# Hybrid decoder step: another way to load and spread the norm's weight row, with turns of the identity ahead of the first token tile

## The diff under test

The weight row of the norm is loaded as a single row of 1024 values, first of all loads, in place of a load that wrote it to all 128 partitions between token tiles 1 and 2. GpSimd writes a row of ones. TensorE multiplies ones by the weight row in two halves of 512, and VectorE copies the two results from PSUM to all partitions of `g_row`. Then, once the constants have landed, TensorE turns the identity 16 times into a bank that nobody reads at that time, and only then turns the parameter rows (`par`) as before.

```diff
+WARM = 16
...
-        ("pro", ["par", "lbm", "lbd0", "lbd1", "lbs", "lbr", "lb", "oml", "noml", "mean"] + per_tile(["xn"], ["lo_a", "lo_b"])
+        ("pro", ["g0", "g1", "par", "lbm", "lbd0", "lbd1", "lbs", "lbr", "lb", "oml", "noml", "mean"] + per_tile(["xn"], ["lo_a", "lo_b"])
...
+        ones = sb("ones", [1, P], where=area)
...
+            sp.dma_start(g_row[0:1, :], norm_in).then_inc(g_loaded, 16)
             load_tokens(0)
             sp.dma_start(ident[:], c_ident).then_inc(consts_loaded, 16)
             sp.dma_start(rows[0:16, :], lb_logits.rearrange("l (h p) -> (l h) p", p=P)).then_inc(consts_loaded, 16)
             sp.dma_start(rows[16:17, :], a_gnorm).then_inc(consts_loaded, 16)
             load_tokens(1)
-            sp.dma_start(g_row[:], norm_in.to_broadcast([P, D])).then_inc(g_loaded, 16)
             load_tokens(2)
...
+            g.memset(ones[:], 1.0).then_inc(pool_done, pool.tick(("pro", 0), "ones"))
             g.memset(eps[:], EPS).then_inc(pool_done, pool.tick(("pro", 0), "eps"))
...
+            t.wait_ge(pool_done, pool.at(pr, "ones"))
+            t.wait_ge(g_loaded, 16)
+            for m in range(2):
+                nc.tensor.matmul(pj[m][:], ones[:], g_row[0:1, half(m)], start=True, stop=True).then_inc(pe_done, pe.tick(pr, f"g{m}"))
             t.wait_ge(consts_loaded, 48)
+            for n in range(WARM):
+                nc.tensor.transpose(ps_d[:, n % 4 * P:(n % 4 + 1) * P], ident[:], ident[:])
             nc.tensor.transpose(ps_e[:, 0:17], rows[0:17, :], ident[0:17, 0:17]).then_inc(pe_done, pe.tick(pr, "par"))
...
+            for m in range(2):
+                v.wait_ge(pe_done, pe.at(pr, f"g{m}"))
+                v.tensor_copy(g_row[:, half(m)], pj[m][:]).then_inc(dve_done, dve.tick(pr, f"g{m}"))
             v.wait_ge(pe_done, pe.at(pr, "par"))
             v.tensor_copy(par[:, 0:17], ps_e[:, 0:17]).then_inc(dve_done, dve.tick(pr, "par"))
...
-            v.wait_ge(g_loaded, 16)
+            v.wait_ge(dve_done, dve.at(pr, "g1"))
```

More of the change, by code:

```diff
@@ L162, in hybrid_step @@
     pe = Steps([
-        ("pro", ["par"] + [f"{s}{t}" for t in range(NC + 1) for s in ("xa", "xb")], 1, 0),
+        ("pro", ["g0", "g1", "par"] + [f"{s}{t}" for t in range(NC + 1) for s in ("xa", "xb")], 1, 0),
         ("head", head_products, HEADS - 1, 0),
@@ L173, in hybrid_step @@
     pool = Steps([
-        ("pro", ["eps"], 1, 0),
+        ("pro", ["ones", "eps"], 1, 0),
         ("head", ["v3_lo", "vexp", "s0e"], HEADS - 1, 0),
```

## The computation

```python
def rmsnorm(x, g):
    xf = x.astype(jnp.float32)
    y = xf * lax.rsqrt(jnp.mean(xf * xf, axis=-1, keepdims=True) + EPS)
    return (y * g.astype(jnp.float32)).astype(x.dtype)
...
    xn = rmsnorm(x, norm_in)
    qa, fa, ia, za, qb, kb, vb, zb, ga, gb = in_projection(xn, w_in)
```

## The kernel as it stood

| | before |
|---|---|
| median of 3 runs | 1286.49 us |
| span of the profiled execution | 1286.4 us |
| time of the profiled execution's own run | not given apart from the three runs |
| TensorE (PE) busy | 1257.7 us, 98% |
| VectorE (DVE) busy | 595.3 us, 46% |
| ScalarE (ACT) busy | 516.3 us, 40% |
| GpSimd (POOL) busy | 257.0 us, 20% |

### Its profile

How to read it: one execution, slowest core, us unless ns; L and a number is a source line. 1 busy time by engine, 2 the same in 40 slices (tenths; PEclk the granted TensorE clock), 3 DMA queues, 4 the chain that set the end, 5 groups by cost and what they waited for, 6 DMA issues and landing times.

```text
span 1286.4 us, 23229 instructions
## 1 busy us (share of the span) xinstructions
PE 1257.7 (98%) x9180; PEld 1207.7 (94%) x9180; DVE 595.3 (46%) x1256; ACT 516.3 (40%) x1017; POOL 257.0 (20%) x119
## 2 busy tenths in 40 slices
PE   5999999999999999999999999999999999999998
PEld 5999999999999999899999999999999999999885
DVE  6756757585647665500000255566665103435222
ACT  6553544535353633611111355555555224114111
POOL 1131312132221312122122210111110122333000
PEclk9999999999999999999999999999999999999999
DMA  6212130212212121211113211111100212331330
GB/s 202 70 36 66 36 82 18 82 34 66 63 53 67 35 66 36 66 46 36 49 49 70 71 33 33 33 33 33 33 17 26 68 49 50 83 81 51 113 119 37
DMA packets 137137, 73.65 MB, mean 57 GB/s; under 512 B 37569, under 2 KB 133522, under 8 KB 137074
## 3 DMA queue, kind: packets, MB, share of 16 engines
q1 hardware_dynamic: 137090, 73.01, 20.6%
HBM read 63.79 MB, written 10.22 MB: 58 GB/s over the span
## 4 chain that ended last, share of the span: by engine, by line
PE 58%; DVE 0%; ACT 0%; issue 0%; ACTq 0%
PE pj L987 40%; PE pj L1003 4%; PE pj L1351 3%; PE ps_a L1351 1%; PE ps_e L1351 1%; PE ps_a L1210 1%; PE ps_e L1248 1%; PE ps_d L1248 1%; PE ps_c L1210 1%; PE ps_b L1351 1%; PE ps_d L1351 1%; PE ps_c L1351 1%; PE ps_c L1235 1%; PE ps_b L1235 1%; PE ps_a L1235 0%; PE ps_e L1235 0%
## 5 line engine op out<-in xcount | busy, mean ns | idle before, releaser
L987 PE MATMUL pj<-xn_h,w_h 128*128 128x352 f32 x1656 | 541.4, 327 | 1.3 <-ACT sgb L893 1.3
L987 PE MATMUL pj<-xn_h,w_l 128*128 128x352 f32 x1656 | 532.7, 322 | 0.0
L987 PE MATMUL pj<-xn_l,w_h 128*128 128x352 f32 x1656 | 532.0, 321 | 0.0
L575 POOL TENSOR_TENSOR w_l<-w_raw,w_h 128x1024 fp32r<-128x1024 f32 x82 | 199.3, 2431 | 776.8 <-ACT w_h L647 748.3
L987 PEld LDWEIGHTS pj<-xn_h,w_h 128*128 128x128 f32 x1656 | 311.3, 188 | 9.0 <-DVE stat L1657 3.0
L987 PEld LDWEIGHTS pj<-xn_l,w_h 128*128 128x128 f32 x1656 | 312.2, 189 | 0.3
L987 PEld LDWEIGHTS pj<-xn_h,w_l 128*128 128x128 f32 x1656 | 311.5, 188 | 0.0
L647 ACT ACTIVATE w_h<-w_raw 128x1024 fp32r<-128x1024 f32 x80 | 84.3, 1054 | 116.7 <-PE pj L987 100.6
L1604 DVE TENSOR_TENSOR mg<-sg,pj 128x352 f32 (+1 forms) x24 | 12.4, 521 | 153.2 <-PE pj L987 150.3
L860 ACT ACTIVATE scores<-scores,stat 128x256 f32<-128x256 f32 (+1 forms) x128 | 61.4, 481 | 0.0
L987 PE MATMUL pj<-hl_l,w_h 128*128 128x352 f32 x168 | 54.2, 323 | 0.0
(11 more groups left out here) (407 smaller groups left out, 2094.9 us busy)
## 6 DMA issues: line engine op xcount, KB each, us to landing
w_raw<-in_w_in_dram SPq DMA_DIRECT2D x132, 256.0 KB, 3.4
x_t<-in_x_prompt_dram SPq DMA_DIRECT2D x8, 512.0 KB, 8.5
s<-in_state_hgrn_dram SPq DMA_DIRECT2D x8, 512.0 KB, 4.3
out_dram<-s SPq DMA_DIRECT2D x8, 512.0 KB, 3.2
w_raw<-in_w_pa_dram SPq DMA_DIRECT2D x16, 256.0 KB, 3.0
w_raw<-in_w_pb_dram SPq DMA_DIRECT2D x16, 256.0 KB, 4.4
wo_raw<-in_w_out_dram SPq DMA_DIRECT2D x8, 512.0 KB, 3.8
x_o<-in_x_prompt_dram SPq DMA_DIRECT2D x8, 512.0 KB, 4.6
```

Of the source, the lines that this page charges most:

```text
L575: g.tensor_tensor(w_l[p][:], w_raw[p][:], w_h[p][:].bitcast(F32), ALU.subtract).then_inc(w_lo_ready, 1)
L987: mm = nc.tensor.matmul(pj[g][:, 0:W], w[:, kt, :], x[:, kt, span(g)], start=(kt == 0 and m == 0), stop=(kt == KT - 1 and m == 2))
```

## On the chip

The kernel needs nearly the same time, 0.31% more.

The changed kernel takes 1289.36 us (median of 18 runs, 1287.1 to 1291.4), the kernel before beside it 1284.26 us (18 runs, 1281.83 to 1288.27). The ratio is 1.0031, with a 95% interval of 1.0023 to 1.0039: slower by 0.31%, or 4.0 us (0.0031 of 1284.26). The two medians alone are 5.1 us apart. The runs of the changed kernel lie on levels about 2 us apart that go with the mean granted clock of TensorE (0.995 to 0.997: 1287.1 to 1287.6 us, seven runs; 0.994: 1289.3 to 1289.7, seven; 0.992: 1291.0 to 1291.4, four), and a profile shows one execution, on one of these levels.

The account below looks back on a forecast made before the run. ScalarE's order of work bounds the first 20 us, then nearly always busy TensorE. Squares about 3.8 us late, less 1.54 us of waiting, put the chain 2.2 us late: forecast 1288.6 us, range 1285.4 to 1290.0 us.

Parts of the forecast that it names:

- The main cause: At the start: 16 identity turns ahead of the parameter turn delay the parameters, ScalarE's squares behind them and the first product.
- a later first product moves the end by about as much: After the first 20 us TensorE is nearly always busy, so a shift of the first products moves the end equally.
- The first term: ScalarE's squares at the start: about 3.8 us late, at 10.1 us, from 3.4 of turns and 0.4 of later constants.
- The step that the weight row's two products are done by then: TensorE at the start: the weight row lands earlier, its two products done when the constants land; no size given.
- The slow case: At the start: constants a microsecond later behind the reordered loads, every turn at the low pace; end at 1289.7 us.
- The deduction: Tile 2's squares on ScalarE no longer wait 1.54 us for their load, which leaves the chain 2.2 us late.
- The rival that would give time back: Scaling of tiles 3 and 4: VectorE may precede GpSimd's subtraction, giving back about 2.1 us, near 1286.5 us; chance 35%.
- The turns did not warm the first tiles: TensorE at the start: the turned identity warms nothing that lasts, as TensorE idles about 3 us until tile 0 is scaled.

## Review

### Why the prediction was partly right

- **The outcome.** The forecast was 1288.6 us and no change beyond 0.2%. Measured were 1289.36 us, within the range, but a ratio of 1.0031 (1.0023 to 1.0039): slower by more than that, and a slower end had been given a chance of 0.27. That the time lies within 0.8 us of the forecast is in part luck. The forecast added 2.1 us to a time before of 1286.49 us; the measured loss is 4.0 us, and the time before was 2.2 us too high, a median of 3 runs against 1284.26 us over 18. The two errors nearly cancel.
- **The main cause was named rightly.** Sixteen turns of the identity stand ahead of the parameter turn in TensorE's order, the parameters stand ahead of all squares in ScalarE's order, and the first product follows the squares. The parameter turn came at 9.76 us in place of 5.07. Shown by three runs: without the turns the kernel took 1.0004 of the time before (0.9994 to 1.0013); with them moved behind the parameter turn, 1.0001 (0.9991 to 1.0011); with them alone added to the kernel before, 1.0019 (1.0010 to 1.0027). That a later first product moves the end by about as much held too: against the kernel with the turns moved behind, the first product of the change is 3.43 us later and its span 3.2 us longer, at the same granted clock.
- **Not all of the 4.0 us is the later start.** At a mean granted clock of 0.997 the changed kernel takes 1287.39 us (6 runs) and the kernel before 1284.49 us (15 of the 29 runs taken of it later, beside the experiments), 2.9 us apart. The rest goes with more runs of the change at a lower clock (11 of 18 at 0.994 or less, against 7 of 29); why there are more is open, and the prediction has no term for it.
- **The first term was too small.** The squares were to start 3.8 us late: 3.4 us of turns and 0.4 us of constants. They were 4.69 us late. The turns took 3.60 us (6.16 to 9.76). The larger part of the error is the start of the turns: 6.16 us, against 5.02 with the old load of the weight row put back, so 1.1 us and not 0.4. Two things end together there. The trace names the constants' load as the last to come, so in this execution it was late by more than was said; with the turns taken out or moved behind, the constants had landed by 5.20 and 5.60 us, so with the same order of loads this varies by almost a microsecond. The step that the weight row's two products are done by then failed too: in those two runs the parameter turn still stood behind the products, 3.55 us after they began (2.33 to 5.88, and 2.27 to 5.82). The slow case that the prediction named, constants a microsecond later with all turns at the low pace, is about what this trace shows.
- **The deduction was not a fixed amount.** The forecast took off 1.54 us, in which ScalarE had waited for token tile 2 in the profile at hand (3.8 less 1.54 is 2.26, put down as 2.2). Against that profile this holds: 4.69 less 1.54 is 3.15 us, and the first product is 3.04 us late. But in a second profile of the unchanged kernel that wait was 0.24 us and the first product started at 16.29 us in place of 17.31, and against this the change is 4.06 us late (20.35 - 16.29). Without the deduction the sum is 3.8 us, or 0.3%, so this step made "slower" into "the same". Two profiles do not tell which wait is the usual one.
- **The rival that would give time back happened, and shows as no gain.** The prediction gave 35% to VectorE scaling tile 3 ahead of GpSimd's subtraction, for about 2.1 us less. VectorE did come first, and TensorE's wait there fell from 2.47 to 0.21 us. But the kernel before seems to have this order in its better runs as well: 16.29 us plus 1265.4 us, the span behind the first product in the changed kernel, gives an estimate of 1281.7 us, and the five shortest spans of the 29 runs taken of it later are 1281.5 to 1281.9. No trace of such a run was taken.
- **The turns did not warm the first tiles, as forecast.** TensorE then had nothing to do from 10.0 to 14.1 us, and four turns of tile 1 still took 0.85 us. Even where the turns, moved behind the parameter turn, ended 1.06 us ahead of tile 0, its first four took 0.90 us. The turns of tile 2 did come at the quick pace, 0.43 us by four, but the first product waited for GpSimd and not for them; whether the sixteen turns had a part in this is not shown.
- **The profile before was of a high execution.** It showed one estimated at 1288.2 us, with a fallen clock at 22 to 26 us that the second profile lacks.

### What to carry to other kernels

Work put into an engine's idle time goes behind the instruction on which other engines wait, not ahead of it: with the weight row loaded as one row, the same sixteen turns cost about 4 us ahead of the parameter turn (ratio 1.0031) and nothing measurable behind it (1.0001). Follow an idle engine's next instruction to its readers before you call the time free. A wait for a load at the start of a kernel is worth what a second profile confirms, since here it differed by 1.3 us between two executions of the same kernel. Compare runs at an equal mean granted clock before you explain the last microseconds.

### What the runs showed of the hardware that was not expected

- In the six profiled executions, who starts first ahead of tile 3, VectorE or GpSimd, went with about 2.2 us of the whole kernel. Where GpSimd began its subtraction (2.37 us) 0.04 us ahead, two scalings on VectorE took 4.60 us in place of 2.48. Where VectorE began 0.10 us ahead, its scaling took 1.29 us and GpSimd's subtraction stretched to 3.43. The Trainium skill, "SBUF — State Buffer", section "Who interferes with whom", says that a VectorE instruction with two inputs in SBUF contends with a GpSimd instruction that reads SBUF, through a shared port pair that is an exclusive lock, and that issue order decides who blocks. The trace agrees: 3.43 less 2.37 is 1.06 us, which with the 0.10 us of head start nearly makes up VectorE's 1.29.
- Busy time on TensorE did not by itself bring the quick turns. With the turns behind the parameter turn it worked with hardly a gap from 2.27 to 9.65 us, and after 1.06 us of idling four turns still took 0.90 us at 10.72; at 23 us four took 0.43. The granted clock is shown as 1.00 in both stretches, so at the start of this kernel that column doesn't tell the pace; the distance between turns does.
- A product of one row with 512 columns in plain f32 held TensorE for 1.70 us at the start, in two passes at the slow pace, though it contracts over a single partition: VectorE's copies of the two halves start at 4.56 and 6.26 us.
